# One transformer layer on one core: norm of the sample rows moved before the block's end, key scores one unit later, transposes of the gathered rows after the first half of the down product

## The diff under test

- Attention block: TensorE does the key scores of sequence i-1 beside unit i, and those of sequence 7 at the end of unit 7 as well. VectorE does `masked(1)` ahead of `queries(1)`, and `queries(2)` at the start of unit 1 instead of within unit 0.
- mLSTM block: the products of the states of sequences 0 and 1 come ahead of the product into psN. The samples' hA is now squared, rooted, scaled, transposed and written to hAT at the end of this block. The same steps are taken out of the finishing block, where ScalarE, VectorE and TensorE did them.
- Expert loop: the transposes of the gathered rows (`gather_t`) move from before the first half of the down product to after it and the second pair of scatter products.
- Semaphores are renamed and moved to the block that now uses them.

```diff
@@ -802,12 +802,19 @@
             for i in range(len(UNITS)):
                 if i + 2 < len(UNITS):
                     scores(i + 2)
-                key_part(i, 1)
+                if i >= 1:
+                    key_part(i - 1, 1)
+                if i == 7:
+                    key_part(7, 1)
                 turned_weights(i)
                 if i == 4:
                     columns()
-                key_part(i, 0)
-                key_part(i, 2)
+                if i >= 1:
+                    key_part(i - 1, 0)
+                    key_part(i - 1, 2)
+                if i == 7:
+                    key_part(7, 0)
+                    key_part(7, 2)
                 values(i)
 
         def evac(act, i):
@@ -917,15 +924,15 @@
 
             queries(0)
             masked(0)
+            masked(1)
             queries(1)
-            masked(1)
             for i in range(len(UNITS)):
+                if i == 1:
+                    queries(2)
                 dve.wait_ge(s_ex, i + 1)
                 link(dve.reciprocal(rl[:, i:i + 1], lsum[:, i:i + 1]))
                 n = 3 * WIDE[UNITS[i][1]]
                 dve.tensor_scalar(pS[:, i % 2, 0:n], pS[:, i % 2, 0:n], rl[:, i:i + 1], None, ALU.mult).then_inc(s_pn, 1)
-                if i == 0:
-                    queries(2)
                 if i >= 1:
                     out(i - 1)
                 if i + 2 < len(UNITS):
...
@@ -1192,12 +1198,12 @@
                                          start=(i == 0 and half == 0), stop=(i == NB - 1 and half == 1))
                 last.then_inc(s_cq, 1)
 
+            pe.wait_ge(s_qmm, 3)
+            state_product(0)
+            state_product(1)
             for g in range(3):
                 last = pe.matmul(psN, spT[:, 7 + g, :], zaw[:, 6 + g, :], start=(g == 0), stop=(g == 2))
             last.then_inc(s_nv, 1)
-            pe.wait_ge(s_qmm, 3)
-            state_product(0)
-            state_product(1)
             pe.wait_ge(s_w_, MH + 1)
             pe.wait_ge(s_hh, 2 * MH)
             pe.matmul(psN_[:, 0:MD + 1], wt[:, 0:P], sv, start=True, stop=True).then_inc(s_num, 1)
@@ -1218,6 +1224,10 @@
                         last = pe.transpose(psA[:, half, q * P:(q + 1) * P], zm[:, t, 2, k * P:(k + 1) * P], ident)
                     last.then_inc(s_hat, 1)
                 state_product(6 + t)
+            pe.wait_ge(s_ha, 9)
+            for half in range(2):
+                pe.wait_ge(s_hae, 3 + half)
+                pe.transpose(psA[:, half, 0:P], zw[:, 3, half * P:(half + 1) * P], ident).then_inc(s_hat, 1)
 
         @block.scalar
         def _(act):
...
@@ -1293,6 +1303,11 @@
             store(act, m_s, mnew[:, 1:1 + NB])
             act.wait_ge(s_nno, 1)
             store(act, n_s, nrow)
+            act.wait_ge(s_hh, 2 * MH + 1)
+            act.wait_ge(s_sq, 8)
+            act.activation(scr, zw[:, 3, :], ACT.Square, accum_out=ssq[:, 8:9]).then_inc(s_sq, 1)
+            act.wait_ge(s_sqd, 2)
+            act.activation(ssq[:, 8:9], ssq[:, 8:9], ACT.Sqrt).then_inc(s_ac, 1)
             for i in range(2):
                 act.wait_ge(s_cst[i], 32 * MH // 2)
             act.wait_ge(s_stored, n_stored[0])
...
@@ -1422,7 +1436,16 @@
             dve.wait_ge(s_cq, NB)
             link(dve.tensor_scalar(ntok, psC[:, 0:MD], SC_(3), None, ALU.mult))
             link(dve.tensor_tensor(ntok, ntok, psN_[:, 0:MD], ALU.add))
-            finish(ntok, sm1[:, 3:4], SC_(1), zw[:, 3, :], scr)
+            finish(ntok, sm1[:, 3:4], SC_(1), zw[:, 3, :])
+            dve.wait_ge(s_sq, 9)
+            dve.tensor_scalar(ssq[:, 8:9], ssq[:, 8:9], 1.0 / MD, EPS, ALU.mult, ALU.add).then_inc(s_sqd, 1)
+            dve.wait_ge(s_ac, 2)
+            link(dve.reciprocal(rsq[:, 8:9], ssq[:, 8:9]))
+            dve.tensor_scalar(zw[:, 3, :], zw[:, 3, :], rsq[:, 8:9], None, ALU.mult).then_inc(s_ha, 1)
+            for half in range(2):
+                dve.wait_ge(s_hat, 5 + half)
+                dve.tensor_tensor(hAT[:, half:KT:2, SEQ:TOK], psA[:, half, 0:P].rearrange("p (h n) -> p h n", h=MH),
+                                  mnc[:, half:KT:2].unsqueeze(2).to_broadcast([P, MH, NS]), ALU.mult).then_inc(s_hae, 1)
     ap.close()
     kvs.close()
     mid.close()
...
@@ -1507,8 +1530,6 @@
                         if beside is not None:
                             beside((2 * t + c) * kt + k)
             else:
-                if sample_wait is not None:
-                    pe.wait_ge(*sample_wait)
                 for k in range(kt):
                     for g in range(4):
                         last = pe.matmul(pX2[32 * g:32 * g + 32, 0:D // 4], xt[:, k, SEQ:TOK], wts[k][:, g * 256:(g + 1) * 256],
@@ -1569,13 +1590,10 @@
             def beside(step):
                 if step >= 5 and (step - 5) % 3 == 0 and (step - 5) // 3 < NB:
                     state_update((step - 5) // 3)
-                if step == 4 * KT - 2:
+                if step == 4 * KT - 1:
                     pe.wait_ge(s_upd, MH * NB)
-                    pe.wait_ge(s_ha, 9)
-                    for half in range(2):
-                        pe.transpose(pT[:, half, 0:P], scr[:, half * P:(half + 1) * P], ident).then_inc(s_hat, 1)
-
-            xs_products(pe, hAT, KT, wa_, [(s_wa, 64, 0)], 0, pX, pX2, s_pa, s_pe_, beside, (s_hae, 6))
+
+            xs_products(pe, hAT, KT, wa_, [(s_wa, 64, 0)], 0, pX, pX2, s_pa, s_pe_, beside)
             xs_products(pe, hBT, 4, wpb, [(s_wb, 32, 0)], 3, pX, pX2, s_pa, s_pe_)
             for t in range(2):
                 pe.wait_ge(s_u, t + 1)
@@ -1703,12 +1721,7 @@
 
         @block.scalar
         def _(act):
-            act.wait_ge(s_hh, 2 * MH + 1)
-            act.activation(plew[:, :], scr, ACT.Square, accum_out=st3[:, 9:10]).then_inc(s_msq, 1)
             for b in range(NB):
-                if b == 4:
-                    act.wait_ge(s_sqd, 2)
-                    act.activation(st3[:, 9:10], st3[:, 9:10], ACT.Sqrt).then_inc(s_ac, 1)
                 if b >= 4:
                     act.wait_ge(s_ct[b % 4], homed(b) + 16)
                 act.dma_start(ctile[b], CT[b].rearrange("p h k v -> p h (k v)")).then_inc(s_ct[b % 4], 16)
@@ -1770,21 +1783,11 @@
                 if b >= 2:
                     dve.wait_ge(s_up, MH * (b - 1))
                 dve.tensor_scalar(km[:, b % 2, :], kk, rows_of[:, b:b + 1], KS, ALU.mult, ALU.mult).then_inc(s_km, 1)
-                if b == 0:
-                    dve.wait_ge(s_msq, 9)
-                    dve.tensor_scalar(st3[:, 9:10], st3[:, 9:10], 1.0 / MD, EPS, ALU.mult, ALU.add).then_inc(s_sqd, 1)
-                    dve.wait_ge(s_ac, 2)
-                    link(dve.reciprocal(st3[:, 10:11], st3[:, 9:10]))
-                    dve.tensor_scalar(scr, scr, st3[:, 10:11], None, ALU.mult).then_inc(s_ha, 1)
                 dve.wait_ge(s_ct[b % 4], homed(b % 4 + 4) + 16 * (b // 4 + 1))
                 for j in range(MH):
                     dve.wait_ge(s_up, MH * b + j + 1)
                     x, n = ctile[b][:, j, :], j * NB + b
                     dve.scalar_tensor_tensor(out=x, in0=x, scalar=decay_[:, n:n + 1], in1=upbank[j], op0=ALU.mult, op1=ALU.add).then_inc(s_upd, 1)
-            for half in range(2):
-                dve.wait_ge(s_hat, 5 + half)
-                dve.tensor_tensor(hAT[:, half:KT:2, SEQ:TOK], pT[:, half, 0:P].rearrange("p (h n) -> p h n", h=MH),
-                                  mnc[:, half:KT:2].unsqueeze(2).to_broadcast([P, MH, NS]), ALU.mult).then_inc(s_hae, 1)
             dve.wait_ge(s_b1, 32)
             dve.tensor_copy(b1hl[:, :], b1f).then_inc(s_b1x, 1)
             dve.wait_ge(s_b1x, 1)
@@ -2041,10 +2044,10 @@
                 if before:
                     scatter(e - 1, (0, 1))
                 down_t(e)
-                gather_t(e + 1)
                 down(e, 4)
                 if before:
                     scatter(e - 1, (2, 3))
+                gather_t(e + 1)
                 down(e, 5)
                 if before:
                     scatter(e - 1, (4, 5))
...
```

More of the change, by code:

```diff
@@ L1002, in layer @@
     s_nm = sem(ap, "s_snegmax")
-    s_ac = sem(front, "s_mact")
+    s_ac = sem(ap, "s_mact")
     s_mt, s_mte, s_mts, s_mtse = (sem(ap, n) for n in ("s_mtrans", "s_mtq_out", "s_mtrans2", "s_mtk_out"))
     s_ms_, s_mm = sem(ap, "s_mscores"), sem(ap, "s_mmax")
[L1006 to L1010, removed]
+    s_arg, s_e, s_w_, s_wk, s_num, s_hh, s_cp, s_co, s_sq = (sem(ap, n) for n in (
+        "s_arg", "s_mexp", "s_mw", "s_wk", "s_num", "s_hh", "s_cprod", "s_cout", "s_msq"))
+    s_sqd = sem(ap, "s_meansqs")
+    s_ha, s_hat, s_hae = sem(ap, "s_ha"), sem(ap, "s_hatrans"), sem(ap, "s_haout")
     s_cst = [sem(ap, "s_cstored0"), sem(ap, "s_cstored1")]
@@ L1259, in squares @@
                     if n:
-                        act.wait_ge(s_msq, n)
-                    act.activation(scr, zm[:, t, 2, hd * MD:(hd + 1) * MD], ACT.Square, accum_out=ssq[:, n:n + 1]).then_inc(s_msq, 1)
+                        act.wait_ge(s_sq, n)
```

(12 more changed lines are left out.)

## What the kernel has to compute

```python
def layer(h, ...):
    xn = rmsnorm(h, norm1)
    mq, mk, mv, mo, mi, mf, aq, ak, av, ga, gb = split_proj(xn, w_in)
    hA, C, n, m = mlstm_branch(...)      # normed per head: x * rsqrt(mean(x * x) + EPS) * m_norm
    outs = [dilated_group(q, k, v, ...) for g in range(3)]
    hB = combine_groups(outs, lses, ...)
    return finish(h, hA, hB, ga, gb, ...)

def finish(h, hA, hB, ga, gb, p, w_pa, w_pb, w_o, norm2, w_router, b_router, w1, b1, w2, b2, norm3, w_ple, w_ple_gate):
    u = sigmoid(ga) * (hA @ w_pa) + sigmoid(gb) * (hB @ w_pb)
    h = h + u @ w_o
    h = h + moe(rmsnorm(h, norm2))       # 32 experts: clamped_swiglu(x @ w1[e] + b1[e]) @ w2[e] + b2[e]
    h = h + (p @ w_ple) * sigmoid(rmsnorm(h, norm3) @ w_ple_gate)
    return h
```

## Baseline

| | |
|---|---|
| time, median of 3 | 1521.26 us (1519.97 to 1523.73) |
| time of the profiled execution | 1519.97 us |
| its span | 1518.2 us |
| TensorE busy | 1450.3 us (96%) |
| VectorE busy | 639.4 us (42%) |
| ScalarE busy | 219.5 us (14%) |
| moved by DMA | 584.07 MB, mean 385 GB/s |
| DMA, 950 to 1480 us | 0.99 busy, 420 GB/s |
| mean granted TensorE clock | 0.995 |

### Its profile

The page is one execution under the profiler, slowest core; times in us unless marked ns, Lnnn a source line. Parts: engine busy times, 40 slices in busy tenths (PEclk is TensorE's granted clock), DMA queues, the critical chain, the costliest instruction groups (busy, mean ns, idle before and its releaser), DMA issues.

```text
span 1518.2 us, 20174 instructions
## 1 busy us (share of the span) xinstructions
PE 1450.3 (96%) x8087; PEld 681.7 (45%) x8087; DVE 639.4 (42%) x1041; ACT 219.5 (14%) x401; POOL 0.3 (0%) x5
## 2 busy tenths in 40 slices
PE   7999999988889989999999999999999999999987
PEld 5777777656644433333333333333333333333333
DVE  6565566463564323333333333333233333323344
ACT  3101010132200121111111111111011011101113
POOL 0000000000000000000000000000000000000000
PEclk9999999999999999999999999999999999999999
DMA  5999999799899878999999999999999999999970
GB/s 213 370 373 381 372 377 387 284 387 364 348 375 421 337 286 344 429 429 428 429 428 428 428 428 429 428 428 429 429 429 428 428 429 428 428 428 429 429 312 33
DMA packets 49119, 584.07 MB, mean 385 GB/s; under 512 B 6124, under 2 KB 8656, under 8 KB 12208
## 3 DMA queue, kind: packets, MB, share of 16 engines
q1 hardware_dynamic: 46760, 573.91, 91.3%
q10 hardware_dynamic: 2312, 9.48, 1.5%
HBM read 569.70 MB, written 67.80 MB: 420 GB/s over the span
## 4 chain that ended last, share of the span: by engine, by line
PE 34%; DMA 29%; ACT 1%; DVE 1%; issue 0%; SPq 0%; DVEq 0%
DMA ring<-w 29%; PE eG L1990 9%; PE eL L1990 9%; PE eY L2032 7%; PE eA L1966 3%; PE eS L2016 2%; PE eC L2021 1%; ACT hBT L2075 1%; PE eG L2226 1%; PE eY L2226 0%; PE eL L2226 0%; PE eC L2226 0%; PE eY L1997 0%; PE eB L2005 0%; PE eG L1981 0%
## 5 line engine op out<-in xcount | busy, mean ns | idle before, releaser
L1990 PE MATMUL eG<-ring,hBT 128*64 128x512 f32 x1008 | 263.1, 600 | 12.6 <-DMA ring<-w 12.6
L1990 PE MATMUL eL<-ring,hBT 128*64 128x512 f32 x1008 | 259.0, 592 | 0.0
L2032 PE MATMUL eY<-ring,hBT 128*64 128x512 f32 x1024 | 233.6, 598 | 8.0 <-ACT hBT L2075 8.0
L2144 DVE SCALAR_TENSOR_TENSOR h<-eS,rgg,h 128x512 f32<-128x512 f32 (+1 forms) x192 | 134.9, 742 | 195.2 <-PE eS L2016 191.4
L2117 DVE TENSOR_SCALAR xT<-eG 128x512 f32<-128x512 f32 x32 | 22.1, 692 | 314.1 <-PE eL L1990 314.1
L1990 PEld LDWEIGHTS eL<-ring,hBT 128*64 128x64 f32 x1008 | 72.4, 137 | 143.9 <-issue 143.9
L465 PE MATMUL psT<-whi,xhi 128*128 128x512 f32 x328 | 132.6, 404 | 0.0
L1990 PEld LDWEIGHTS eG<-ring,hBT 128*64 128x64 f32 x1008 | 65.2, 136 | 143.0 <-issue 109.9
L2032 PEld LDWEIGHTS eY<-ring,hBT 128*64 128x64 f32 x1024 | 67.9, 136 | 137.2 <-issue 121.6
L465 PE MATMUL psT<-wlo,xhi 128*128 128x512 f32 x328 | 128.6, 392 | 0.0
L465 PE MATMUL psT<-whi,xlo 128*128 128x512 f32 x328 | 127.7, 389 | 0.0
(11 more groups left out here) (451 smaller groups left out, 1265.2 us busy)
## 6 DMA issues: line engine op xcount, KB each, us to landing
ring<-w SPq DMA_DIRECT2D x190, 2048.0 KB, 22.2
wraw<-w_in SPq DMA_DIRECT2D x42, 1024.0 KB, 8.4
k_s<-cache_k SPq DMA_DIRECT2D x8, 2040.0 KB, 13.1
v_s<-cache_v SPq DMA_DIRECT2D x8, 2040.0 KB, 13.5
kv<-KT_cache SPq DMA_DIRECT2D x8, 1792.0 KB, 9.2
ring<-CT ACTq DMA_DIRECT2D x8, 1024.0 KB, 13.1
C_s<-ring SPq DMA_DIRECT2D x8, 1024.0 KB, 19.4
k_s<-cache_k SPq DMA_DIRECT2D x4, 2032.0 KB, 12.0
```

The lines of the kernel that those rows point to most:

```text
L1990: last = pe.matmul(ps[64 * hh:64 * hh + 64, :], xgT[:, k % 4, (k // 4) * CAP:(k // 4 + 1) * CAP], src[:, c, col:col + 512], start=False, s ...
L2032: last = pe.matmul(pY[64 * hh:64 * hh + 64, :], acT[:, k % 4, (k // 4) * CAP:(k // 4 + 1) * CAP], ring[:, c, col:col + 512], start=False, ...
L2144: dve.scalar_tensor_tensor(out=x, in0=pSc[c][0:R, :], scalar=rgg[0:R, t:t + 1], in1=x, op0=ALU.mult, op1=ALU.add).then_inc(S["acc"], 1)
```

## Forecast, written ahead of the run

The stream of expert weights was taken to set the end. The terms 0.5 + 0.5 + 3.1 - 0.8 + 1.5 = +4.8 us gave a forecast of 1526.0 us, range 1520.5 to 1530.5.

## Measured

Run time went up by 0.97%.

| | before | after |
|---|---|---|
| time, median | 1521.15 us (4 runs) | 1537.06 us (4 runs, 1535.15 to 1538.77) |
| ratio | | 1.0097 (95%: 1.0082 to 1.0111) |
| span of the profiled execution | 1518.2 us | 1533.6 us |
| mean granted TensorE clock | 0.995 | 0.988 |
| TensorE busy | 1450.3 us | 1457.5 us |

By the medians of four runs each the kernel became 15.9 us slower. The ratio puts it at 14.8 us (12.5 to 16.9), and the median of all 21 executions of the changed kernel on record is 1535.99 us. The work is the same; where the time went is read by cutting both timelines at the same events. The third and fifth cuts are the write of the samples' hA and the first gather of the experts.

The account below looks back on a forecast made before the run.

Parts of the forecast that it names:

- The late key scores cost 1.5 us: Attention block: unit 0 loses its filler key parts and the last unit gets them, 0.86 plus about 1 less 0.4, +1.5 us.
- 0.4 us gained at the start: Attention block: 0.4 us taken off at the start, within the +1.5 us for the moved key scores.
- The norm ahead of the block's end costs 3.1 us, less 0.8 given back, so 2.3: mLSTM block's end: the samples' hA norm becomes serial, +3.1 us; the next block gives back about 0.8 in transposes and waiting.
- Under 1.0 us in each expert is absorbed: Expert loop: weights take 29.38 us per expert, TensorE 28.39, so the 0.60 us standstill for four transposes fits.
- the 1.0 I had put down: Expert loop: 0.5 us for the first experts, before the stream is dense, and 0.5 us for the last one.
- A delay ahead of the loop moves the whole stream: Before the expert loop: a delay moves the whole weight stream, because the first expert loads wait for TensorE.
- The reordered masks only move work: Attention block: VectorE's reordered mask work moves queries and removes none; no term in the sum.

## Review

### Why the prediction was wrong

The main cause of the 15.9 us (14.8 by the ratio) is that the key scores were moved one unit later: alone, that made the kernel 10.5 us slower (1532.64 us against 1522.14), and putting them back in the changed kernel took 8.4 to 9.5 us off (1527.57 us against medians of 1535.99 and 1537.06). Most of it is one tile, the last of the eight key tiles, which then arrived too late. With the keys late but this tile not loaded, or with only sequence 0 late and every tile loaded, the kernel was within 2.9 and 2.7 us of the one before. The attention block is made of eight units, 0 to 7; each ends with its value products, the softmax weights times the values.

- **"The late key scores cost 1.5 us": this step failed.** It costed the work of TensorE alone: what leaves unit 0, what comes to unit 7. Of that, the extra products of unit 7 were sized well: without the late tile, from the start of unit 6's value products to the last copy took 6.97 us, against 5.28 before, so 1.7. What was left out:
  - The load. The three key buffers are given back by the same products that were moved. Tile 7 was issued 9.5 us ahead of its use and landed in 9.1 us, which the trace of before showed: the slack was 0.4 us. Each tile's buffer came free a unit later, while the last tile was wanted in the same unit. That left 5.8 us for a load that took 9.3, and TensorE stood idle for 3.5 us.
  - The clock. After that wait the granted clock was 0.66 over 350 to 360 us, so in part at 1.2 GHz, and six transposes took 1.54 us instead of 0.88. The same stretch of the whole change, from unit 6's value products on, took 12.77 us: 5.28 as before, 1.7 of extra products, 3.5 of waiting, and the remaining 2.3 the slow clock.
  - Unit 0. The wait for VectorE's weights that the key products had covered was 3.03 us (before, 1.23), and the clock fell behind it too (0.77 over 310 to 320 us; six score products took 2.77 us instead of 1.46). I had counted 0.4 us gained at the start; up to unit 6's value products the changed kernel lost 2.25 us.
- **That a wait costs only its length was assumed without being said.** The sum had no term for the clock. The Trainium skill (TensorE: Matmul & The Clock Gate, "HAM oscillation — how this bites in real kernels") says that a matmul loop which stops for a load is throttled meanwhile and goes on cold. The trace agrees: 3.49 us of waiting, then eight products in 1.93 us that had taken 1.06.
- **"The norm ahead of the block's end costs 3.1 us, less 0.8 given back, so 2.3": the cost was right in its mechanism and roughly in its size; what is given back was not seen.** The gap between the write of the samples' hA and the first product of the finishing block grew from 0.80 to 3.43 us, so by 2.6. The finishing block, from its first product to the first gather of the experts, took 114.21 us in the changed kernel and 113.65 with this part alone, against 113.80. Its first twelve products ran at a lower clock (8.05 and 7.19 us instead of 5.42), but that is not all of the reason: with only the key scores late, and the finishing block as before, they took 7.11 us and the block 114.30. Over all eight kernels the block took 113.48 to 114.30 us, whether its start was fast or slow. Two later waits of TensorE, 0.59 and 0.72 us in the kernel before, are gone in the changed one and take up part of a slow start. Alone, this part cost 3.7 us (ratio 1.0026, 1.0011 to 1.0040; so 1.7 to 6.1 us), a range that holds the 2.3.
- **"Under 1.0 us in each expert is absorbed": right.** The period of TensorE went from 28.39 to 28.83 us, under the 29.37 of the weights, and the DMA still ended the loop. Alone, the moved transposes cost 1.7 us (ratio 1.0009, 0.9998 to 1.0020), within the error of none and of the 1.0 I had put down; had TensorE set the loop's time, it would have been 31 times 0.44, so 13.6.
- **"A delay ahead of the loop moves the whole stream": right.** The first gather came 15.1 us later (553.89 against 538.83), the end 15.4 us later. With the right sum in front, this step would have given the right time.
- **"The reordered masks only move work": not so as it stood, but without visible weight here.** In the changed kernel with the key scores put back in their own unit, TensorE waited 2.59 us for `queries(1)` (before, 0.51). With the keys late there is no key product in unit 0 to wait for it, and the whole change's attention block (62.59 us) was no longer than that of the keys moved alone (63.98).

The three parts measured alone add up to 10.5 + 3.7 + 1.7 = 15.9 us, against 15.9 by the medians and 14.8 by the ratio. That the first two agree to the tenth is luck, as the intervals of the parts are 1.7 to 2.6 us either way each.

### What to carry to other kernels

When work that gives back a buffer is moved later, look at the load behind it, not only at the engine: compare for each tile the time from issue to use with the time from issue to landing. A shift by one step of a loop with a fixed end takes the slack from the last tiles, which get their buffer a step later but are wanted in the same step. The Trainium skill (Perfetto Trace Analysis, "Optimization Strategy") says that the same gap coming again and again can mean too few buffers for the next tile. Here the gap came once, 3.5 us in the last unit, so no trace here shows the repeated case, and a fourth key buffer wasn't tried.

Filler work in TensorE's waits is done for nothing, and taking it out can cost more than the longer wait. The gap of 3.5 us in the last unit cost 5.8 us with the slow products behind it. That the filler kept the clock up in unit 0 is likely, but not shown for each execution: without it the clock was at 0.50 to 0.57 right behind the wait in the changed kernel, with the last tile not loaded and with only sequence 0 late, and with it at 1.00 there in four traces, in one of which it had fallen ahead of the key products all the same (below).

### What the runs showed of the hardware

The granted clock can fall at the same place in one execution and stay in another. Up to the middle of the mLSTM block, the kernel before and the one with only the samples' norm moved have the same instructions, and wait 2.34 us in both for the exponentials. These are their rows for the transposes after the wait and the products behind them, first of before:

```profile
359.93 1.31 PE L1141 MATMUL psA<-ca,ssS 128*128 128x128 f32 x10 [2.34 <-ACT ssS L1265]
361.07 1.89 PE L1106 MATMUL mC<-h,vaug 128*128 128x256 f32 x8
```

and then of the other:

```profile
360.41 2.40 PE L1140 MATMUL psA<-ca,ssS 128*128 128x128 f32 x10 [2.34 <-ACT ssS L1268]
362.60 3.62 PE L1105 MATMUL mC<-h,vaug 128*128 128x256 f32 x8
```

The granted clock from 360 to 365 us was 1.00 in the first and 0.50 in the second. From the end of the attention block to the write of hA the eight profiled executions took between 72.98 and 75.98 us. So a comparison of two single traces carries 3 us of this, and the +1.5 us of the mLSTM block in the table above is not evidence of a cost there; the medians of several runs are.

The attention block shows the same in unit 0. The kernel before and the one with only the transposes in the expert loop moved have the same instructions there. These are their 18 score products ahead of the softmax wait, first of before, at a clock of 1.00, and then of the other, at 0.66 from 310 to 315 us:

```profile
309.29 2.90 PE L771 MATMUL psS<-za 128*128 128x128 f32 x18 [0.83 <-DVE za L892]
```

```profile
310.22 4.57 PE L771 MATMUL psS<-za 128*128 128x128 f32 x18 [0.83 <-DVE za L892]
```

It cost 0.3 us there (53.2 us for the block against 52.85), as the wait behind them became shorter.

After the waits of 3.5 to 4.0 us in unit 7 (two traces) and of about 3.8 us ahead of the finishing block (three traces) the clock had fallen each time. After the waits of 2.8, 2.8 and 3.0 us in unit 0 it had as well; around the 1.9 us with only the keys late it was low both ahead and behind; and the 2.59 us in the run with the keys in place left it at 1.00 over 310 to 320 us. Ahead of the finishing block, waits of 2.49, 2.50 and 2.60 us left the first twelve products at 5.42 us, while one of 2.56 us and one of 3.11 us were followed by 7.11.
